# The MLP's pair loop turned by one down unit, and its weight-block sums moved from VectorE to GpSimd

### What is the reference?

```python
def sqrelu_mlp(x, w1, w2):          # w1: 1024 x 4096, w2: 4096 x 1024
    h = jax.nn.relu(x @ w1)
    return (h * h) @ w2

x = layer_norm(DN_ALPHA * x + mix, ln1_g[layer], ln1_b[layer])
x = layer_norm(DN_ALPHA * x + sqrelu_mlp(x, mlp_w1[layer], mlp_w2[layer]), ln2_g[layer], ln2_b[layer])
```

### What was edited?

Two things. The plan, PE's loop and DVE's additions are turned by one down unit: a pair now begins with the down unit (q - 1, 2j), has (q - 1, 2j + 1) ahead of the product T4, and ends with T4. And `weight_sums` runs on POOL, for all 12 pairs one behind the other, at the head of `mlp_pool`; DVE waits for S4 in the place in which it made the sums.

```diff
--- before.py
+++ after.py
@@ -70,8 +70,9 @@
         out = part("w1", 0)
         for p, (q, j) in enumerate(PAIRS):
             m = 8 * q + 2 * j
+            out += [(f"w2_{l}", m - 8, 8)]
             out += [(f"w1_{l}", m, 8), (f"s12_{l}", p, 8), (f"s4_{l}", p, 4), (f"w1_{l}", m + 1, 8)]
-            out += [(f"w2_{l}", m - 8, 8), (f"w2_{l}", m - 7, 8)]
+            out += [(f"w2_{l}", m - 7, 8)]
         return out + part("w2", 3)
 
     def ffn(l):
@@ -248,22 +249,22 @@
                 PAIR_AT.update({a0: (l, p, "first"), a0 + 1: (l, p, "S2"), a0 + 2: (l, p, "S4"), a0 + 3: (l, p, "S3")})
         w_sum = signal("w_sum")
 
-        def weight_sums(dve, l, p):
+        def weight_sums(pool, l, p):
 
             a0 = PAIR_AT[l, p]
             one, two, four, other = [RAW[:, (a0 + i) % NW, :] for i in range(4)]
             lo, hi = slice(0, 512), slice(512, 1024)
-            dve.wait_ge(raw[a0 % NW], a0)
-            dve.wait_ge(raw[(a0 + 3) % NW], a0 + 3)
-            dve.wait_ge(unit_done, a0 + 1 - NW)
-            dve.e.tensor_tensor(two[:, lo], other[:, lo], other[:, hi], ALU.add).then_inc(*w_sum.at((l, p, "S1")))
-            dve.wait_ge(w_sum, (l, p, "S1"))
-            dve.e.tensor_tensor(two[:, hi], two[:, lo], one[:, lo], ALU.subtract).then_inc(*w_sum.at((l, p, "S2")))
-            dve.e.tensor_tensor(other[:, lo], one[:, lo], other[:, lo], ALU.subtract).then_inc(*w_sum.at((l, p, "S3")))
-            dve.wait_ge(w_sum, (l, p, "S2"))
-            dve.wait_ge(unit_done, a0 + 2 - NW)
-            dve.e.tensor_tensor(four[:, lo], one[:, hi], two[:, hi], ALU.subtract).then_inc(*w_sum.at((l, p, "S4")))
-            dve.wait_ge(w_sum, (l, p, "S4"))
+            pool.wait_ge(raw[a0 % NW], a0)
+            pool.wait_ge(raw[(a0 + 3) % NW], a0 + 3)
+            pool.wait_ge(unit_done, a0 + 1 - NW)
+            pool.e.tensor_tensor(two[:, lo], other[:, lo], other[:, hi], ALU.add).then_inc(*w_sum.at((l, p, "S1")))
+            pool.wait_ge(w_sum, (l, p, "S1"))
+            pool.e.tensor_tensor(two[:, hi], two[:, lo], one[:, lo], ALU.subtract).then_inc(*w_sum.at((l, p, "S2")))
+            pool.e.tensor_tensor(other[:, lo], one[:, lo], other[:, lo], ALU.subtract).then_inc(*w_sum.at((l, p, "S3")))
+            pool.wait_ge(w_sum, (l, p, "S2"))
+            pool.wait_ge(unit_done, a0 + 2 - NW)
+            pool.e.tensor_tensor(four[:, lo], one[:, hi], two[:, hi], ALU.subtract).then_inc(*w_sum.at((l, p, "S4")))
+            pool.wait_ge(w_sum, (l, p, "S4"))
 
         def load_weights(sp, u):
             name, at, kb = PLAN[u]
@@ -294,7 +295,7 @@
             for u in range(dve.units, min(upto, len(PLAN))):
                 n, s = PLAN[u][2] * 128, u % NW
                 if u in PAIR_AT and PAIR_AT[u][2] == "first":
-                    weight_sums(dve, *PAIR_AT[u][:2])
+                    dve.wait_ge(w_sum, (*PAIR_AT[u][:2], "S4"))
                 dve.wait_ge(w_hi, u)
                 if u in GATE_CUT:
                     gate, cut = gate_cut(s)
@@ -1184,6 +1185,7 @@
             for p, (q, j) in enumerate(PAIRS):
                 a0 = PAIR_AT[l, p]
                 one, two, four, other = range(a0, a0 + 4)
+                down(q - 1, 2 * j)
                 if p:
                     pe.wait_ge(p_copy, (l, p - 1, "C21"))
                 times(one, 0, True, BANK_P, (FRONT, 0), p).then_inc(*p_mm.at((l, p, "M1")))
@@ -1199,10 +1201,9 @@
                 times(four, 0, False, BANK_R, (BACK, 1), p).then_inc(*unit_done.at(four))
                 pe.wait_ge(p_copy, (l, p, "U2"))
                 times(other, 0, False, BANK_P, "T3", p).then_inc(*p_mm.at((l, p, "U3")))
-                down(q - 1, 2 * j)
+                down(q - 1, 2 * j + 1)
                 pe.wait_ge(p_sum, (l, p, "C22"))
                 times(other, 1, False, BANK_P, "T4", p).then_inc(*unit_done.at(other))
-                down(q - 1, 2 * j + 1)
             p = len(PAIRS) - 1
             pe.until[BANK_P], pe.until[BANK_Q], pe.until[BANK_R] = [(p_copy, (l, p, "C21"))], [(p_sum, (l, p, "C11"))], [(p_sum, (l, p, "C12"))]
             for m in range(4):
@@ -1299,10 +1300,7 @@
             for p, (q, j) in enumerate(PAIRS):
                 a0 = PAIR_AT[l, p]
                 last = p == len(PAIRS) - 1
-                if j:
-                    add(q - 1, 2 * j - 1)
-                elif p:
-                    add(q - 2, 7)
+                add(q - 1, 2 * j)
                 split_lo(dve, a0 + 6)
                 dve.wait_ge(unit_done, a0)
                 dve.wait_ge(p_copy, (l, p, "M1"))
@@ -1316,12 +1314,11 @@
                 dve.e.tensor_tensor(c2[:, LATE], PS[BANK_P][:, EARLY], s3, ALU.add).then_inc(*p_sum.at((l, p, "C22")))
                 low(q, 2 * j, c1)
                 split_lo(dve, a0 + 9)
-                add(q - 1, 2 * j)
+                add(q - 1, 2 * j + 1)
                 square(q, 2 * j + 1, c2, [(p_sum, (l, p, "C22")), (p_copy, (l, p, "C21"))])
                 low(q, 2 * j + 1, c2)
                 if not last:
                     split_lo(dve, a0 + 11)
-            add(2, 7)
             for m in range(8):
                 v = None if m < 4 else 0
                 take(m, v)
@@ -1339,6 +1336,8 @@
             return take
 
         def mlp_pool(pool, l):
+            for p in range(len(PAIRS)):
+                weight_sums(pool, l, p)
             for m, v in [(m, None) for m in range(4)] + LAST_FOUR[:3]:
                 stat_pool(pool, 2 * l + 1, m, v, X[:, m, :], mixed(("mlp", l, 3))(m, v))
```

### What did one profiled run look like?

How to read it: one execution, slowest core, us unless ns; L and a number is a source line. 1 busy time by engine, 2 the same in 40 slices (tenths; PEclk the granted TensorE clock), 3 DMA queues, 4 the chain that set the end, 5 groups by cost and what they waited for, 6 DMA issues and landing times.

```text
span 2315.4 us, 34156 instructions
## 1 busy us (share of the span) xinstructions
PE 2287.4 (99%) x13864; PEld 1966.9 (85%) x13866; DVE 1564.8 (68%) x2418; ACT 1129.3 (49%) x1959; POOL 258.6 (11%) x232
## 2 busy tenths in 40 slices
PE   8989999999999999999999999999999999999999
PEld 7778889999988989998978888888888889888887
DVE  6798786766688777666776777636486547775455
ACT  5656464443377554433555654434255556444332
POOL 0041310000321400000520101100010001110000
PEclk9999999999999999999999999999999999999999
DMA  5220222323222222233221233333221113233221
GB/s 206 84 75 2 66 72 101 101 91 128 95 97 91 75 90 100 92 110 119 88 92 57 71 109 100 96 95 96 93 94 57 55 37 110 91 100 96 96 91 64
DMA packets 60604, 207.60 MB, mean 90 GB/s; under 512 B 7024, under 2 KB 9120, under 8 KB 60320
## 3 DMA queue, kind: packets, MB, share of 16 engines
q1 hardware_dynamic: 59536, 202.40, 26.7%
q0 software_dynamic: 640, 2.76, 0.3%
q10 hardware_dynamic: 272, 0.26, 0.0%
HBM read 201.93 MB, written 2.10 MB: 88 GB/s over the span
## 4 chain that ended last, share of the span: by engine, by line
PE 86%; DVE 6%; issue 3%; ACT 3%; POOL 1%; DMA 0%; SPq 0%; another core or an unknown queue 0%; DVEq 0%; POOLq 0%
PE ps L331 23%; PE ps L332 23%; PE ps L333 23%; PE ps L1150 3%; PE ps L1152 3%; PE ps L1151 3%; DVE WL L304 1%; DVE TM L677 1%; PE ps L3226 1%; PE ps L392 1%; PE ps L3197 1%; PE ps L3210 1%; ACT WH L289 1%; PE ps L393 1%; PE ps L394 1%
## 5 line engine op out<-in xcount | busy, mean ns | idle before, releaser
L304 DVE TENSOR_TENSOR WL<-RAW,WH 128x1024 fp32r<-128x1024 f32 (+2 forms) x425 | 502.5, 1197 | 234.1 <-ACT WH L289 232.0
L331 PE MATMUL ps<-XH,WH 128*128 128x512 f32 (+1 forms) x1728 | 642.3, 372 | 8.5 <-DVE WL L954 6.1
L333 PE MATMUL ps<-XH,WL 128*128 128x512 f32 (+1 forms) x1728 | 627.1, 363 | 0.0
L332 PE MATMUL ps<-XL,WH 128*128 128x512 f32 (+1 forms) x1728 | 627.0, 363 | 0.0
L289 ACT ACTIVATE WH<-RAW 128x1024 fp32r<-128x1024 f32 (+2 forms) x425 | 425.8, 1014 | 100.7 <-DVE RAW L261 49.7
L331 PE MATMUL ps<-H,WH 128*128 128x512 f32 (+1 forms) x1200 | 431.9, 360 | 0.0
L332 PE MATMUL ps<-H,WH 128*128 128x512 f32 (+1 forms) x1200 | 430.6, 359 | 0.0
L333 PE MATMUL ps<-H,WL 128*128 128x512 f32 (+1 forms) x1200 | 429.9, 358 | 0.0
L331 PEld LDWEIGHTS ps<-XH,WH 128*128 128x128 f32 x1728 | 326.9, 189 | 70.4 <-issue 8.5
L333 PEld LDWEIGHTS ps<-XH,WL 128*128 128x128 f32 x1728 | 326.9, 189 | 50.7
L332 PEld LDWEIGHTS ps<-XL,WH 128*128 128x128 f32 x1728 | 327.2, 189 | 50.1 <-issue 2.2
(11 more groups left out here) (473 smaller groups left out, 3222.2 us busy)
## 6 DMA issues: line engine op xcount, KB each, us to landing
RAW<-in_w SPq DMA_DIRECT2D x128, 512.0 KB, 3.5
RAW<-in_up SPq DMA_DIRECT2D x88, 512.0 KB, 3.5
RAW<-in_dn SPq DMA_DIRECT2D x32, 512.0 KB, 3.5
RAW<-in_hyb SPq DMA_DIRECT2D x20, 512.0 KB, 3.5
RAW<-in_qkv SPq DMA_DIRECT2D x18, 512.0 KB, 3.5
RAW<-in_kvf SPq DMA_DIRECT2D x17, 512.0 KB, 3.6
RAW<-in_rin SPq DMA_DIRECT2D x16, 512.0 KB, 3.5
RAW<-in_dn SPq DMA_DIRECT2D x16, 384.0 KB, 3.1
```

The costliest lines, as they stand in the source:

```text
L304: dve.e.tensor_tensor(WL[:, s, 0:n], RAW[:, s, 0:n], f32(WH[:, s, 0:n]), ALU.subtract).then_inc(*w_lo.at(u))
L331: pe.e.matmul(out, wh, xh, start=first, stop=False)
L332: pe.e.matmul(out, wh, xl, start=False, stop=False)
L333: return pe.e.matmul(out, wl, xh, start=False, stop=last)
```

### What were the times without the change?

| | us |
|---|---|
| median of 3 runs | 2317.07 (2317.01 to 2317.19) |
| the profiled execution | 2317.23 |
| its span, first to last instruction | 2315.4 |
| PE busy | 2287.4 (99% of the span) |
| DVE busy | 1564.8 (68%) |
| ACT busy | 1129.3 (49%) |
| POOL busy | 258.6 (11%) |

### What happened to the run time?

About level: a run takes 0.28% more time than it did.

The changed kernel takes 2323.15 us (median of 9 runs, 2322.13 to 2324.72) against 2317.07 us (9 runs) before: a ratio of 1.0028, 95% interval 1.002 to 1.0037, so 6.1 us slower. 2323.0 was forecast. The profiled execution took 2322.78 us, its span is 2321.0.

The account below looks back on a forecast made before the run. PE, busy 99%, was taken as the bound. 2317.2 us - 6.2 (old entry) + 5.8 (new entry) + 6.2 (group ends) = 2323.0; range 2315 to 2330, the forecast's own 2320 to 2326.

Parts of the forecast that it names:

- The bound: PE busy 99% of the span; freeing DVE gains only PE's waits for it, at most 7.9 us in the MLPs.
- The old entry's wait: Pair loop entry, once per layer: PE's wait for ACT's copy of M1 goes, covered by a down unit; 6.2 us won.
- a wait of 1.4 at four group ends: Behind pairs 3 and 7 of each layer, PE waits for the feature's low part; 1.55 with start, 6.2 us in all.
- The entry: Pair loop entry: DVE and POOL take turns reading SBUF, feature 7's low part comes late; 2.9 us twice, 5.8.
- The lower bound, no turns: Entry if DVE and POOL did not hold each other up: low part at 338.3, a wait of 0.1 us, twice.
- The clock, once: PE's granted clock falls once, as in the kernel before: 1.7 us off and 1.7 on.
- POOL as the bound of every pair: Rival: sums of 2.20 each make M1 wait for C21 at 18 changes of pair; 2355 us, chance 0.05.
- The free entry: Rival: DVE and POOL do not hold each other up at the entry, 0.2 for 5.8 us; 2317.4, chance 0.19.
- the short sums: Rival: POOL's sums take 0.93 each, group-end waits go, entry's shrinks to 1.4; 2312.1 us, chance 0.09.

Follow-up runs that it names:

- pool_only: Kernel before the change, old order of pairs, with only the weight sums moved to POOL: 2319.1 us, ratio 1.0008.
- turn_late_splits: Order turned, all sums on DVE, pair 0's sums ahead of feature 6, entry splits of `one` and `two` behind the last feature's low part: 2308.77 us, ratio 0.9965.
- entry_no_reads: Changed kernel with pair 0's sums left out, POOL filling S1, S2, S4 with memsets and S3 on 8 columns: 2315.5 us, ratio 0.9992.
- turn_only: Order turned as in the change, sums left on DVE: 2313.97 us, ratio 0.9986 against the kernel before.
- the run with both re-orderings: Changed kernel, all sums on POOL, with second feature ahead of the splits waiting for S4 and entry splits behind feature 7: 2309.39 us, ratio 0.9967.
- feature_first: Changed kernel with a pair's second feature ahead of the splits that wait for S4, on ACT and DVE: 2315.51 us, ratio 0.9994.
- dve_at_ends: Changed kernel with the sums of pairs 4 and 8, made inside pairs 3 and 7, back on DVE: 2315.5 us, ratio 0.9995.
- sums_twice: Changed kernel with S1, S2 and S4 made twice in every pair on POOL, each waiting for the first: 2383.41 us, ratio 1.0286.
- entry_late_splits: Changed kernel with DVE's entry splits of `one` and `two`, ACT's split of `two` and rounding of T3 behind feature 7: 2316.98 us, ratio 0.9999.

### Why was the prediction right?

**The bound.** That freeing DVE is worth only PE's waits for it: the move alone took 57 us of work off DVE and the time did not fall (pool_only), and the fastest kernel keeps the sums on DVE. The most that could be won in the MLPs was put at 7.9 us; the pair loops of that kernel (turn_late_splits) are 515.0 - 507.2 = 7.8 shorter than before.

**The old entry's wait, 6.2 us: gone**, by the cover of the down unit; it stays where the order is the old one (pool_only).

**S4 2.55 us later, low 10.75 behind S1, a wait of 1.4 at four group ends: 6.2 us.** Measured 5.19 - 2.65 = 2.54; 10.74; 1.37 to 1.46 idle, and 1.7 each with restart, 6.7 in all. Both ways of making the low part earlier, DVE's sums there or the second feature ahead of the splits, remove exactly these four. One phrase of this step was wrong: the cover before was a down unit and six products, 5.46 + 8.64 = 14.1 us, two thirds of a pair and not a pair and a half; no number rested on it.

**The entry, 2.75 and 2.9 with the start, twice: 5.8 us.** Measured 2.51 idle; from start to start 2.90 - 0.23 = 2.67, and 0.11 for the slow matmul, 2.8 twice. The turns came in the order written down. The whole entry stands 0.3 us earlier in this execution (the rest of T2 at 325.42, where the earlier trace rows have 325.72); that apart the low part ended where it was computed, at 340.65 against 340.95. The lower bound, no turns, is what entry_no_reads shows: no wait there. Both bounds have the sums off DVE; what the sum does not say is that the turned order with the sums left on DVE waits nearly as long there, 2.16 (turn_only), so most of this term is the price of the turn and not of the move.

The terms for the group ends and the entry were off by +0.5 and -0.2, which partly cancel; the pair loops grew by 5.85 where the sum had 5.8.

**The clock, once.** In the two pair loops of the profiled execution it was so. Ahead of them the kernel before had one fall more, which the prediction did not count and the changed kernel's execution does not have:

```profile
165.00:170.00 5.00, 3.89 (x34) 2.94 (x34) 4.77 (x14) 1.82 (x7) 0.00 (x0) 0.66 0.00 0
```

One fall was put at 1.7 us. Where one of the two layers has it, its pair loop is 1.5 longer than the other (258.25 to 256.78 before, 261.19 to 259.69 in the change). Several times came out below what was expected: entry_no_reads and the run with both re-orderings 1.5 and 1.1 below their ranges, feature_first and dve_at_ends 1.5 below their one number. By the profiles the pair loops of dve_at_ends and feature_first are 6.8 shorter than the change's, which is four waits of 1.7, and those of entry_no_reads 7.6, two waits of 2.8 and the fall of 1.5 for the most part; so in the pair loops the waits and the clock account for the gain. The medians of all three say 7.6 less than the change; what that has over 6.8 in the first two is not settled. Ahead of the pair loops, in code that is the same in all eleven profiled executions, PE's first 2001 matmuls take 258.3 to 260.3 us, so a difference of a microsecond in the whole time need not come from the MLP; the runs of one kernel lie up to 3.3 us apart. The clock is part of that: of the change's nine runs the four with a mean granted clock of 0.999 took 2322.1 to 2322.8 us, the three with 0.998 took 2323.2 to 2324.5, the two with 0.997 took 2324.6 and 2324.7.

**The rivals.** POOL as the bound of every pair did not come, but its place and kind were right: with S4 some 4 us later M1 waits for C21 at 18 changes of pair (sums_twice). The size in that run's expectation was off, 1.17 for 1.6, and the clock, which the prediction had at one fall, makes more of such waits than the waits themselves let expect. The free entry and the short sums are excluded by the rows above: 1.28 to 1.31 a sum, and turns at the entry. One size was wrong in an expectation: late splits at the entry were to leave 0.65 us of wait a layer and left 0.16 and 0.17.

### What carries over to other kernels?

Before turning a loop by one step, list for each consumer how much of the bounding engine's work lies between it and the last instruction of its producer: here a rotation that filled one hole took 14 us of cover (a down unit and six products) from another place, and that loss came only behind the two iterations in twelve that end a group, and only with the later sums. Moving work to a free engine helps nothing unless somebody waits for the engine it leaves; it lengthens the chain when the new engine is slower, and it stretches the instructions of both engines where the two read SBUF at once, as at the entry here. Where a chain is late, look first at what stands ahead of it in its engine's queue and is wanted later: putting the feature ahead of the splits took away four of the six waits with the sums as slow as before.

### What did the hardware show that was not expected?

A long stop of PE costs more than its own length: towards the end of a stop of 5.6 us and behind it the clock was at 1.2 GHz (0.51 in the window 437.00 to 444.00, the stop ended at 439.88), while behind the twelve stops of 1.30 to 1.46 us (the change, entry_no_reads, entry_late_splits) it was 1.00. In between it is open: behind the ten entry stops of 2.5 to 2.9 us in five profiled executions (before, the change, pool_only, dve_at_ends, feature_first) it fell six times. POOL and DVE met here only where both read SBUF: a 128x512 sum of POOL stretched DVE's split from 1.22 to 2.31, a 128x512 memset left it at 1.22.
